# Two expert-weight copies under way at a time in the mixer, and 16 experts copied in place of 14

### What does this kernel compute?

```python
DEPTH, SEQ, D_MODEL, N_EXPERTS, D_EXPERT = 2, 2048, 1024, 64, 512   # top-1 of 8 groups, top-2 of its 8 experts

def reference(x, ...):
    h = x
    for l in range(DEPTH):
        # mixer: dilated attention in 3 groups of 4 heads, and mean pooling, merged by gates, one output projection
        h = h + hybrid_mixer(rmsnorm(h, norm_mix_g[l]), w_in[l], rel_bias, pool_w[l], ...)
        h = h + hierarchical_moe(rmsnorm(h, norm_ffn_g[l]), w_router_group[l], w_router_expert[l],
                                 w_gate_e[l], w_up_e[l], w_down_e[l])
    return rmsnorm(h, norm_final_g)

def expert_block(args):              # in hierarchical_moe: 128 rows of one expert
    xb, e = args
    h = jax.nn.silu(xb @ w_gate_e[e]) * (xb @ w_up_e[e])
    return h @ w_down_e[e]
```

### What does the change do?

The copies use two semaphores in turn, and copy k waits for copy k - 2, so that two are under way. 16 experts are copied (7, 10, 14, 17, ... 56, 59) in place of 14 (7, 11, ... 59), 48 tiles in place of 42. The points between which the copies are issued move from 8, 18, 27 to 10, 21, 31. Several other semaphores are merged (wu with wo, band with biasb, root with mexp, xnb with fin, v_ones with xe_clear), with counts fitted; the hunks of these that are left out rename and recount only.

```diff
--- before.py
+++ after.py
...
@@ -26,7 +26,7 @@
 NXE, NYE, LOOK = 8, 8, 6
 NHA, NYA = 8, 6
 
-COPIED = tuple(range(7, 63, 4))
+COPIED = tuple(7 + 7 * i // 2 for i in range(16))
 NCOPY = 3 * len(COPIED)
 
 
...
@@ -378,13 +378,11 @@
         elif kind == "u":
             tt = key[1]
             if tt == 0:
-                e.wait_ge(sem("wu"), 16 * (l + 1))
+                e.wait_ge(sem("wu_wo"), 16 * (2 * l + 1))
             for cc in range(8):
                 t = e.matmul(out=bk, lhsT=xnT[:, cc, tt * 128:(tt + 1) * 128], rhs=wu[:, cc, :], start=(cc == 0), stop=(cc == 7))
         elif kind == "p":
             _, g, c = key
-            if l == 0 and g == 0 and c == 0:
-                e.wait_ge(sem("band"), 16)
             evacuated(e, l, ("u", min(15, 4 * c + 4)))
             gs = slice(g * 128, (g + 1) * 128)
             sts = [s for s in range(4 * c - 1, 4 * c + 5) if 0 <= s < NT]
...
@@ -764,7 +762,7 @@
 
     def act_mexp(e, l, c):
         e.wait_ge(sem("mdd"), l * 4 + c + 1)
-        e.activation(out=maa[:], in_=mdd[:], func=AF.Exp).then_inc(sem("mexp"), 1)
+        e.activation(out=maa[:], in_=mdd[:], func=AF.Exp).then_inc(sem("act_small"), 1)
 
     def act_attn(e, l):
         for s in range(NSLOTS):
...
@@ -981,7 +979,7 @@
         for g in range(3):
             t = e.tensor_tensor(out=v4(mdd[:, g, :]), in0=v4(mnm[:]), in1=ng[g], op=ALU.subtract)
         t.then_inc(sem("mdd"), 1)
-        e.wait_ge(sem("mexp"), l * 4 + c + 1)
+        e.wait_ge(sem("act_small"), l * 12 + 8 + c + 1)
         for g in range(3):
             step(e.tensor_tensor(out=v4(mee[:, g, :]), in0=v4(maa[:, g, :]), in1=dn[g], op=ALU.mult))
         after_step(e)
...
@@ -1285,7 +1283,7 @@
         pool_qkv(e, l, 1)
         e.dma_start(out=biasb[:], in_=bias_d).then_inc(sem("biasb"), 16)
         if l == 0:
-            e.dma_start(out=band[:], in_=band_d).then_inc(sem("band"), 16)
+            e.dma_start(out=band[:], in_=band_d).then_inc(sem("biasb"), 16)
 
     def pool_sum(e, n, tt):
         k = n * NT + tt
...
@@ -1296,10 +1294,10 @@
     def pool_copies(e, l, k0, k1):
 
         for k in range(k0, k1):
-            if k > 0:
-                e.wait_ge(sem("copy"), 16 * (l * NCOPY + k))
+            if k > 1:
+                e.wait_ge(sem("copy%d" % (k % 2)), 16 * (l * NCOPY // 2 + k // 2))
             src = (wg_d, wu_d, wd_d)[k % 3][l, COPIED[k // 3]].rearrange("(p c) n -> p (c n)", p=128)
-            e.dma_start(out=wb_d[k], in_=src).then_inc(sem("copy"), 16)
+            e.dma_start(out=wb_d[k], in_=src).then_inc(sem("copy%d" % (k % 2)), 16)
 
     def pool_mixer(e, l):
         if l == 1:
...
@@ -1316,28 +1314,29 @@
                 e.wait_ge(sem("h1s%d" % i), 16 * NT // NHA)
         for i in range(2):
             e.dma_start(out=wgt[:, i, :, :].rearrange("p c n -> p (c n)"), in_=w_gates_d[l][:, i, :]).then_inc(sem("wgt"), 16)
-        pool_copies(e, l, 0, 8)
+        pool_copies(e, l, 0, 10)
         projected(e, l, ("v", 1, 19))
-        e.dma_start(out=wu[:].rearrange("p c n -> p (c n)"), in_=w_u_d[l]).then_inc(sem("wu"), 16)
-        pool_copies(e, l, 8, 18)
+        e.dma_start(out=wu[:].rearrange("p c n -> p (c n)"), in_=w_u_d[l]).then_inc(sem("wu_wo"), 16)
+        pool_copies(e, l, 10, 21)
         projected(e, l, ("v", 2, 16))
         e.dma_start(out=wpa[:].rearrange("p j n -> p (j n)"), in_=w_pa_d[l]).then_inc(sem("wpa"), 16)
-        pool_copies(e, l, 18, 27)
+        pool_copies(e, l, 21, 31)
         e.wait_ge(sem("pv"), l * 48 + 48)
-        e.dma_start(out=wo[:].rearrange("p c n -> p (c n)"), in_=w_out_d[l]).then_inc(sem("wo"), 16)
+        e.dma_start(out=wo[:].rearrange("p c n -> p (c n)"), in_=w_out_d[l]).then_inc(sem("wu_wo"), 16)
         projected(e, l, ("o", 3))
         for n in range(4):
             pool_weight(e, l, n // 3, n % 3)
-        pool_copies(e, l, 27, NCOPY)
-        e.wait_ge(sem("copy"), 16 * (l + 1) * NCOPY)
+        pool_copies(e, l, 31, NCOPY)
+        for i in range(2):
+            e.wait_ge(sem("copy%d" % i), 16 * (l + 1) * NCOPY // 2)
         e.wait_ge(sem("pb"), (l + 1) * 32)
         for n in range(4, 15):
             pool_weight(e, l, n // 3, n % 3)
         e.wait_ge(sem("t2"), (l + 1) * 32)
         e.wait_ge(sem("yT"), (l + 1) * 32)
         for i in range(NXE):
-            e.memset(xe[i][:], 0.0).then_inc(sem("xe_clear"), 1)
-        e.wait_ge(sem("xe_clear"), NXE * (l + 1))
+            e.memset(xe[i][:], 0.0).then_inc(sem("cleared"), 1)
+        e.wait_ge(sem("cleared"), (NXE + 2) * (l + 1))
         e.wait_ge(sem("wout"), 2 * NT * (l + 1))
         for j in range(2):
             pool_weight(e, l, 5, j)
```

More of the change, by code:

```diff
@@ L417, in pe_xn @@
     def pe_xn(e, l, tt):
-        e.wait_ge(sem("xnb"), l * NT + tt + 1)
+        e.wait_ge(sem("normed"), l * NT + tt + 1)
         if tt >= 2:
@@ L441, in pe_score @@
         if v == 0:
-            e.wait_ge(sem("biasb"), 16 * (l + 1))
+            e.wait_ge(sem("biasb"), 16 * (l + 2))
             e.wait_ge(sem("xnT_act"), l * 8 + 8)
@@ L482, in pe_attn @@
     def pe_attn(e, l):
-        e.wait_ge(sem("v_ones"), 2 * (l + 1))
+        e.wait_ge(sem("cleared"), l * (NXE + 2) + 2)
         for s in range(NSLOTS):
@@ L527, in pe_wout @@
         if t_ == 0:
-            e.wait_ge(sem("wo"), 16 * (l + 1))
+            e.wait_ge(sem("wu_wo"), 16 * (2 * l + 2))
             e.wait_ge(sem("ov"), l * 48 + 48)
@@ L707, in act_root @@
         e.wait_ge(sem("var"), l * 8 + p + 1)
-        e.activation(out=rstd[:, 2 * p:2 * p + 2], in_=rstd[:, 2 * p:2 * p + 2], func=AF.Sqrt).then_inc(sem("root"), 1)
+        e.activation(out=rstd[:, 2 * p:2 * p + 2], in_=rstd[:, 2 * p:2 * p + 2], func=AF.Sqrt).then_inc(sem("act_small"), 1)
     def act_xnT(e, l, tt):
@@ L851, in act_final @@
                 if p > 0:
-                    e.wait_ge(sem("fin"), tt + 1)
+                    e.wait_ge(sem("normed"), 2 * NT + tt + 1)
                     e.dma_start(out=out_d[tt * 128:(tt + 1) * 128, :], in_=hA[tt % NHA][:]).then_inc(sem("h1s%d" % (tt % NHA)), 16)
@@ L904, in dve_rstd @@
                         op1=ALU.add).then_inc(sem("var"), 1)
-        e.wait_ge(sem("root"), n * 8 + p + 1)
+        e.wait_ge(sem("act_small"), n * 12 + p + 1)
         step(e.reciprocal(out=rstd[:, 2 * p:2 * p + 2], in_=rstd[:, 2 * p:2 * p + 2]))
@@ L910, in dve_xn @@
         e.scalar_tensor_tensor(out=xnb[tt % 2][:], in0=hA[tt % NHA][:], scalar=rstd[:, tt:tt + 1], in1=gv[:],
-                               op0=ALU.mult, op1=ALU.mult).then_inc(sem("xnb"), 1)
+                               op0=ALU.mult, op1=ALU.mult).then_inc(sem("normed"), 1)
     def dve_xnT(e, l, tt):
@@ L1255, in dve_final @@
                 e.scalar_tensor_tensor(out=hA[tt % NHA][:], in0=hA[tt % NHA][:], scalar=rstd[:, tt:tt + 1], in1=gv[:],
-                                       op0=ALU.mult, op1=ALU.mult).then_inc(sem("fin"), 1)
+                                       op0=ALU.mult, op1=ALU.mult).then_inc(sem("normed"), 1)
     def dve_program(e):
@@ L1309, in pool_mixer @@
         for i in range(2):
-            e.memset(vS[i][:, :, :, 64:65], 1.0).then_inc(sem("v_ones"), 1)
+            e.memset(vS[i][:, :, :, 64:65], 1.0).then_inc(sem("cleared"), 1)
         pool_qkv(e, l, 2)
@@ L1428, in sp_h @@
             if n < 2:
-                e.wait_ge(sem("xnb"), n * NT + tt - NHA + 1)
+                e.wait_ge(sem("normed"), n * NT + tt - NHA + 1)
             if n > 0:
@@ L1479, in sp_mixer @@
     def sp_mixer(e, l):
-        e.wait_ge(sem("xnb"), (l + 1) * NT)
+        e.wait_ge(sem("normed"), (l + 1) * NT)
         for v in range(32):
```

### Where does the old version spend its time?

One profiled execution on the slowest core, in us unless ns is written; L12 is line 12 of the kernel. 1 busy time (PEld: TensorE's weight loads), 2 busy tenths in 40 slices (PEclk: granted clock), 3 DMA queues, 4 the chain that ended last, 5 costly groups with the idle time before them and its releaser, 6 DMA issues.

```text
span 3932.6 us, 59990 instructions; the slowest of 8 cores (3877.5 to 3932.6 us)
## 1 busy us (share of the span) xinstructions
PE 2649.0 (67%) x22258; PEld 1833.0 (47%) x22544; DVE 1116.6 (28%) x2081; ACT 894.1 (23%) x1637; POOL 950.4 (24%) x1111
## 2 busy tenths in 40 slices
PE   4997899457666666666269979964766666666650
PEld 2544354346555545554126534543555555555540
DVE  2344454351111111111253454544311111111115
ACT  3334222002122212122142342210222122121212
POOL 0000000015333334342220000010444334333314
PEclk8888888669778888788568888985998889888875
DMA  7777885929999999999677778875699999999975
GB/s 164 121 124 124 143 153 126 206 55 198 191 203 192 198 200 196 199 193 193 169 213 128 118 132 155 160 162 112 135 197 204 190 205 193 197 201 198 198 174 202
DMA packets 169160, 670.84 MB, mean 171 GB/s; under 512 B 61814, under 2 KB 78326, under 8 KB 114992
## 3 DMA queue, kind: packets, MB, share of 16 engines
q0 software_dynamic: 119536, 553.33, 76.6%
q1 hardware_dynamic: 44736, 96.88, 7.9%
q10 hardware_dynamic: 4608, 16.78, 1.1%
HBM read 1458.01 MB, written 184.29 MB: 418 GB/s over the span
## 4 chain that ended last, share of the span: by engine, by line
PE 56%; DMA 12%; another core or an unknown queue 11%; issue 8%; DVE 6%; ACT 6%; POOL 0%; ACTq 0%; DVEq 0%; SPq 0%; POOLq 0%
PE ps_S L654 14%; PE ps_B L654 7%; PE ps_S L629 6%; PE ps_S L509 6%; ACT xeT L829 4%; PE ps_B L362 4%; DMA mo_scr<-obf 3%; PE ps_B L629 3%; PE ps_B L644 3%; DMA xt_scr<-xtk 3%; PE ps_B L370 2%; PE ps_B L536 2%; PE ps_S L522 2%; DMA ws<-w_up_e 1%
## 5 line engine op out<-in xcount | busy, mean ns | idle before, releaser
L654 PE MATMUL ps_S<-xeT,ws 128*128 128x128 bf16 x8192 | 583.0, 241 | 381.6 <-ACT xeT L829 165.6
L654 PEld LDWEIGHTS ps_S<-xeT,ws 128*128 128x128 bf16 x8192 | 554.6, 120 | 405.7 <-issue 405.6
L654 PE MATMUL ps_B<-xeT,ws 128*128 128x128 bf16 x3968 | 289.2, 243 | 208.0 <-DMA ws<-w_up_e 93.8
L654 PEld LDWEIGHTS ps_B<-xeT,ws 128*128 128x128 bf16 x3968 | 274.3, 121 | 220.3 <-issue 220.3
L1240 DVE TENSOR_TENSOR hw<-sil,ps_S 128x512 bf16<-128x512 f32 x128 | 88.0, 688 | 943.1 <-PE ps_S L654 943.1
L629 PE MATMUL ps_S<-ws,hw 128*128 128x512 bf16 x884 | 259.8, 443 | 106.4 <-DMA ws<-w_down_e 67.7
L509 PE MATMUL ps_S<-xnT,wgt 128*128 128x512 bf16 x996 | 260.4, 418 | 3.9 <-ACT th L788 1.3
L829 ACT COPY xeT<-ps_B 128x1024 bf16<-128x1024 bf16 x190 | 192.3, 1012 | 291.4 <-PE ps_B L644 291.4
L362 PE MATMUL ps_B<-xnT,wqkv 128*128 128x512 bf16 x736 | 222.8, 454 | 51.3 <-DVE xnT L915 36.7
L1376 POOL DMA_INDIRECT xe<-xt_scr,xix x190 | 201.0, 1058 | 204.6 <-DVE xix L1209 147.3
L1384 POOL DMA_INDIRECT y_scr<-ye,yix x190 | 197.7, 1040 | 198.7 <-DVE ye L1229 143.9
(11 more groups left out here) (192 smaller groups left out, 3546.2 us busy)
## 6 DMA issues: line engine op xcount, KB each, us to landing
ws<-w_gate_e POOLq DMA_DIRECT2D x100, 1024.0 KB, 58.5
ws<-w_up_e POOLq DMA_DIRECT2D x100, 1024.0 KB, 64.3
ws<-w_down_e POOLq DMA_DIRECT2D x100, 1024.0 KB, 66.5
ws<-wb_scr POOLq DMA_DIRECT2D x84, 1024.0 KB, 57.6
wb_scr<-w_gate_e POOLq DMA_DIRECT2D x28, 1024.0 KB, 10.6
wb_scr<-w_up_e POOLq DMA_DIRECT2D x28, 1024.0 KB, 10.4
wb_scr<-w_down_e POOLq DMA_DIRECT2D x28, 1024.0 KB, 10.7
hp_scr<-hE SPq DMA_DIRECT2D x32, 512.0 KB, 8.7
```

What stands on the lines that cost most here:

```text
L654: t = e.matmul(out=bank(n)[:, fc * 128:(fc + 1) * 128], lhsT=w[:, c, fc, :], rhs=xeT[k][:, c, :], start=(c == 0), stop=(c == 7))
```

### How long did it take before?

| | |
|---|---|
| time, median of 3 runs | 3927.6 us (3893.09 to 3956.74) |
| profiled execution, its time | 3933.7 us |
| its span, slowest core (4) | 3932.6 us |
| spans of the 8 cores | 3877.5 to 3932.6 us |
| TensorE busy | 2649.0 us (67%) |
| VectorE / ScalarE / GpSimd busy | 1116.6 / 894.1 / 950.4 us |
| software DMA queue, share of 16 engines | 76.6% |
| mixer stages of core 4, about | 0 to 850 and 1900 to 2770 us |
| expert stages of core 4, about | 850 to 1900 and 2770 to 3830 us |

### What happened to the run time?

Change in run time: +14.3%.

The kernel with the change took 4460.15 us (median of 4 runs, 4445.22 to 4479.54), the kernel before on the same chip 3926.73 us: ratio 1.1433, 95% interval 1.1383 to 1.1484. The profiled execution took 4445.22 us; its slowest core (0) has a span of 4444.2 us, and the other cores lie at 4357.2 and above. Some executions show a lower granted clock on one half of the chip and take longer: the ratios in this text leave those out, and where two times lie close, only executions with a mean granted clock of 0.83 or more on every core are compared.

The account below looks back on a forecast made before the run. The prediction took the expert stages to be bound by DMA, the software queue being busy 100.7% of the first. Sum: 3927.6 - 31 (bf16 tiles) + 10 (attention's stores), about 3907 us, rounded to 3905 us, range 3862 to 3943.

Parts of the forecast that it names:

- The expert stages: Expert stages: 12 more weight tiles read as bf16 save 2.6 us each, 31 us in all, on the path.
- the earlier end of the copies: Mixer's end: the 48 copies finish sooner, but GpSimd already idles 31 us waiting for TensorE, so no gain.
- the 12 added copies: Mixers: 12 more copies, 10.4 us each with one under way, fit before TensorE's last pooled block.
- the cost of a second copy under way: Attention: denser copies stretch the landings of its output stores, 8% of about 120 us, +10 us.
- the strongest case against me: Attention: stores land in 9 us, not 6; +60 us, 3957 us; worse passes 4006; slower by over 2%: 0.05.
- A second step: Mixers: two copies under way finish the 48 sooner than one did the 42, so landings stretch over a shorter time.
- the part with the gates and output projection: Mixer projections: no cost charged, since they run on TensorE without waits like those for the attention's stores.

### Why was the prediction wrong?

The prediction was 3905 us, within 3862 to 3943; the kernel took 4460.15 us.

The expert stages were right. With two more experts per layer read as bf16 I expected 31 us less (2.6 us for each of 12 tiles); the two stages were 39 us shorter, and with two copies under way and 14 experts in place of 16 they were 41 us longer again. With 16 experts and one copy under way they were 24 us shorter than before, so the two added experts are worth 24 to 41 us, and the 31 us lie between.

That the earlier end of the copies brings nothing was right: GpSimd waited for TensorE behind the last copy, 143 us in layer 1 after the change. That the 12 added copies fit even one at a time wasn't quite so: with 16 experts and one copy under way TensorE waited 41 us in all for the output projection's weights, which are loaded behind 31 copies.

The step that failed is the cost of a second copy under way for the mixer's small transfers. I put it at 8% of the 120 us that the chain showed for the attention's stores, +10 us, and in the strongest case against me at stores of 9 us in place of 6. Measured, a store took 42.9 us while copies were under way, against 5.6 us before, and the two mixers took 272 and 277 us longer, 187 and 192 us of that by the end of the attention. I had scaled an average; what changed was the way in which the transfers get through. A second step failed with it: I took it that two under way would copy faster, so that the dense stretch would be short. In the same 82 us of the attention seven copies were issued before and after, and the software queue moved 8.29 and 9.44 MB, 14% more. One copy at a time had already moved 88% of what two did, and the second mainly filled the gaps between two. Third, I charged nothing to the part with the gates and output projection. There ScalarE's wait for the stores of the normalised tokens rose from 147 to 403 us in all, with single waits of up to 73 us, and TensorE's matmuls of the gates waited up to 63 us behind it. That part of the two mixers took 84 and 85 us longer.

The main cause of the outcome, stated outright: two whole-tile copies under way leave no gap in the software queue, and its 32 KB packets take 4.74 us each on a DMA engine. A store of the attention has 128 rows, 8 for each of 16 engines if they are spread evenly. In the trace some 16 rows passed in every 4 to 5 us, one for each engine between two such packets. By that a store takes 8 x 4.74 = 38 us, an estimate near the measured median of 42.9 us. The attention has four buffers for these stores, so VectorE waited for a buffer up to 30 us at a time, 369 us in all against 94. TensorE was busy 39% to 43% of the time beside copies against 81% between them, and in the same 82 us beside copies it did 118 matmuls in place of 552.

A slower TensorE isn't the cause. Its granted clock in these 82 us was 0.66 against 0.83, but over the first mixer (from 100 us on) its busy time for nearly as many matmuls (3397 and 3403) was 565 us after and 613 us before. What grew was its idle time.

What shows it: with one copy under way and all else of the change kept, the kernel took 3871 us, no more than before. So the six added tiles per layer, the issue points and the merged semaphores didn't cause the loss. With two under way and only 14 experts copied it took 4382 us. With copies issued in pairs, each pair waiting for the whole of the one before, it took 4066 us: a gap once in two copies gives most of it back.

Two things are needed for the full loss, and each was taken away by itself. With two whole tiles under way but cut into 4 KB packets of 0.52 us the kernel took 4077 us and a store 12.7 us. With packets of 32 KB but two half tiles under way it took 3943 us and a store 6.7 us, though the queue was busy 96.4% of the time. With half tiles and 4 KB packets together it took 3909 us. Neither the packet size nor the fullness of the queue is the cause alone. What fits all of these is large packets with another always waiting behind; that last reading was made from these runs, and none was made to test it.

The Trainium skill, page "DMA: Bandwidth & Descriptors", section "Queues, rings and completion order", states that each DMA engine round-robins between its queue rows "at *packet* granularity". The trace agrees where the copy queue never ran out: about 16 small packets, as many as there are engines, in every 4 to 5 us, beside copy packets of 4.74 us. The rule could have been applied to the prediction. The trace before held the size and duration of the copies' packets (32768 B, 2.91 us), and a store beside a queue that never runs empty comes by them to an estimate of 8 x 2.91 = 23 us, four times the 5.6 us measured. That such a packet takes 4.74 us beside a second copy was seen only in the trace after.

The other half of the change was worth having. Copying 16 experts with one copy under way took 3834.58 and 3836.91 us, against 3889.47 to 3900.29 us of the kernel before, all with a granted clock of 0.83 or more on every core: about 60 us, 1.5% less. Its expert stages account for 24 us of that. Where the rest comes from stays open, since the trace of the kernel before is of a core at a clock of 0.800 and that of this one at 0.843.

### What carries over to other kernels?

Before putting a second background transfer in flight, ask whether the first leaves bandwidth unused, or only a gap that others live in: compare the time from issue to issue (10.7 us here, and 9.5 us with two) with what would be won. Look up which small transfers on other queues sit on a path with few buffers, count their packets for each DMA engine, and multiply by the duration of one packet of the background transfer. And if two must be under way, keep what stands queued small: half tiles cost 1% or nothing here, while whole tiles in small packets still cost 4.4%. The best kernel measured here was the plain one: two more experts copied, one copy under way at a time.

### What did the hardware show that I had not expected?

- Cutting a copy into column halves made its packets 4096 B in place of 32768 B (0.49 us and 4.74 us each), and the copying was no slower by count: 14 halves were issued in the 82 us in which 7 whole tiles had been.
- A 32768 B packet of a copy took 2.91 us (median) with one copy under way and 4.74 us with two, while the bytes moved rose by 14% only. So the share of time that a queue's packets take (66.2% and 102.3%) is no measure of how many more bytes it could move; why a packet takes longer beside a second copy, and what bounds the copying, wasn't tried.
- The median landing time of the stores, over the mixer, fell with the change from 6.0 to 2.0 us while the kernel lost 14%: 19 of the 32 stores of layer 0 were sent in the stretches without copies and landed in 1.6 us; the other 13 took a median of 38.7 to 58.7 us by stretch. The longest transfer of that tensor took 82.7 us.
